# Moving the normalization of a state-space mixer within its schedule: two finishing banks instead of four, an earlier last turn, and fill work placed elsewhere

## The diff under test

The last group's turn goes from step 40 to step 39, and the list is one step shorter. The normalized tiles use PSUM banks 4 and 7 in turn, where they used 4, 7, 5 and 6, and are made in two pairs: the first pair at the end of the step behind the mean, the second at the start of the next one, behind the rests of the first. The transposes wait for the last masked scores instead of for these rests. The early pieces behind tile 39 are spread otherwise, and a small logarithm ahead of the inverse root is left out.

```diff
-SSD_TURN = [10, 20, 30, 40]
-SSD_FILL = [(0, 1, 1), (0, 1, 0), (0, 0, 1), (0, 0, 1), (0, 0, 1), (0, 0, 1), (1, 0, 2)]
+SSD_TURN = [10, 20, 30, 39]
...
-    for n in range(SSD_LAST + 10):
+    for n in range(SSD_LAST + 9):
...
-        if SSD_LAST <= n < SSD_LAST + len(SSD_FILL):
-            tiles = [fill(count) for count in SSD_FILL[n - SSD_LAST]]
+        if n == SSD_LAST:
+            tiles = [[], fill(1), fill(1)]
+        elif SSD_LAST < n < SSD_LAST + 6:
+            tiles = [fill(1), [], fill(1 if n < SSD_LAST + 3 else 2)]
         if conv:
             ev.append(("evict", n - 1, 0))
         if conv and state is not None:
             ev.append(("taps", n - 1, 0))
+        if n - 2 in norm_at:
+            ev += [(what, norm_at[n - 2], part) for what, part in (("rest", 0), ("normed", 1), ("rest", 1))]
...
         if post:
             ev.append(("sum", *post))
-        if n - 1 in norm_at:
-            ev.append(("normed", norm_at[n - 1], 0))
         if conv:
             ev += [("round", n - 1, 0), ("silu", n - 1, 0)]
...
         if n - 1 in norm_at:
-            ev.append(("rest", norm_at[n - 1], 0))
-        if n == SSD_LAST + 7:
+            ev.append(("normed", norm_at[n - 1], 0))
+        if n == SSD_LAST + 6:
             ev += fill(16 - early)
...
     def turn(g, part):                                      # TensorE
             if g == 0:
                 pe.wait_ge(k.s("ssd_decays"), 2)
+            else:
+                pe.wait_ge(k.s("ssd_m"), SSD_R * g)
             pe.wait_ge(k.s("banks_free"), k.evicted(job, ssd_tile(ssd_when(g, 5))))
         for c in ((0, 1), (2,), (3,))[part]:
-            if g and c < 2:
-                pe.wait_ge(k.s("ssd_y_split"), SSD_TG * (g - 1) + c + 3)
...
 def finish_bank(t):
-    return (4, 7, 5, 6)[t]
+    return 7 if t % 2 else 4
...
     def root(g, _):                                         # ScalarE
-        act.activation(b.ea, k.p("eps"), ACT.Ln)
...
-    def normed(g, _):                                       # ScalarE
-        for t in range(SSD_TG):
+    def normed(g, part):
+        for t in (2 * part, 2 * part + 1):
...
-    def normed(g, _):                                       # VectorE
-        dve.wait_ge(k.s("ssd_rstd"), g + 1)
-        dve.wait_ge(k.s("ssd_gated"), SSD_TG * (g + 1))
-        dve.wait_ge(k.s("ssd_m"), SSD_R * (g + 1))
-        for t in range(SSD_TG):
+    def normed(g, part):
+        if part == 0:
+            dve.wait_ge(k.s("ssd_rstd"), g + 1)
+            dve.wait_ge(k.s("ssd_gated"), SSD_TG * (g + 1))
+        for t in (2 * part, 2 * part + 1):
             n = SSD_TG * g + t
+            if part:
+                dve.wait_ge(k.s("ssd_y_split"), n - 1)
...
-    def rest(g, _):                                         # VectorE
-        for t in range(SSD_TG):
+    def rest(g, part):
+        for t in (2 * part, 2 * part + 1):
```

## What the kernel has to compute

```python
y = (y_diag + y_off).reshape(bsz, s, SSD_HEADS, P) + xs.reshape(...) * d_skip[:, None]
y = y.reshape(bsz, s, D_INNER) * jax.nn.silu(z.astype(jnp.float32))
y = _rmsnorm(y.reshape(bsz, s, G, D_INNER // G), ones).reshape(bsz, s, D_INNER) * norm_w
return y.astype(h.dtype) @ w_out          # G = 4 groups
```

## Baseline

| | |
|---|---|
| median of 3 runs | 1830.07 us (1828.48 to 1830.18) |
| profiled execution: time, span of the trace | 1828.48 us, 1826.7 us |
| busy: TensorE, VectorE, ScalarE, GpSimd | 1783.4, 1185.9, 1140.7, 1185.7 us |
| TensorE busy from 480 to 540, 540 to 600 us | 59.04, 59.05 us |
| TensorE busy from 600 to 625, 625 to 650, 650 to 672 us | 24.03, 24.11, 20.95 us |
| TensorE clock granted in these stretches | 1.00 |

### One profiled run, no edit

The page is one execution under the profiler, slowest core; times in us unless marked ns, Lnnn a source line. Parts: engine busy times, 40 slices in busy tenths (PEclk is TensorE's granted clock), DMA queues, the critical chain, the costliest instruction groups (busy, mean ns, idle before and its releaser), DMA issues.

```text
span 1826.7 us, 25423 instructions
## 1 busy us (share of the span) xinstructions
PE 1783.4 (98%) x8912; PEld 1122.1 (61%) x8912; DVE 1185.9 (65%) x1972; ACT 1140.7 (62%) x1601; POOL 1185.7 (65%) x1688
## 2 busy tenths in 40 slices
PE   7989999999999999999999999999999999999999
PEld 3545666655666556666666866666657777566665
DVE  6886777137988755777137956775247887477730
ACT  7978666457877657666464767665543444766642
POOL 6647777875545458777875027778864554487785
PEclk9999999999999999999999999999999999999999
DMA  6324444443223325444443014344432322244443
GB/s 228 115 64 167 150 150 139 164 139 117 73 90 93 93 71 175 148 149 144 159 134 94 24 36 149 140 150 152 148 121 81 93 81 81 93 143 150 146 157 120
DMA packets 64926, 224.80 MB, mean 123 GB/s; under 512 B 7328, under 2 KB 8864, under 8 KB 64544
## 3 DMA queue, kind: packets, MB, share of 16 engines
q1 hardware_dynamic: 64224, 221.69, 36.2%
q10 hardware_dynamic: 576, 1.49, 0.2%
HBM read 221.05 MB, written 2.10 MB: 122 GB/s over the span
## 4 chain that ended last, share of the span: by engine, by line
PE 80%; DVE 9%; ACT 6%; issue 4%; POOL 1%; DMA 1%; SPq 0%; DVEq 0%; ACTq 0%
PE psum L284 23%; PE psum L294 22%; PE psum L326 12%; PE psum L330 11%; PE psum L1718 3%; PE psum L1301 1%; PE psum L2112 1%; DVE psum L1526 1%; ACT w_big L242 1%; PE psum L2095 1%; PE psum L2131 1%; POOL w_rest L258 1%; PE psum L1290 1%; DVE psum L1611 1%; ACT x_big L352 1%
## 5 line engine op out<-in xcount | busy, mean ns | idle before, releaser
L258 POOL TENSOR_TENSOR w_rest<-w_panel,w_big 128x256 bf16<-128x256 f32 (+1 forms) x1674 | 1179.8, 742 | 622.6 <-ACT w_big L242 622.6
L284 PE MATMUL psum<-x_big,w_big 128*128 128x512 f32 x2248 | 656.1, 425 | 12.7 <-ACT x_big L352 11.5
L294 PE MATMUL psum<-x_rest,w_rest 128*128 128x512 bf16 x2248 | 555.3, 382 | 2.2 <-POOL w_rest L258 2.2
L242 ACT ACTIVATE w_big<-w_panel 128x1024 fp32r<-128x1024 f32 (+3 forms) x425 | 422.8, 1019 | 175.3 <-PE psum L330 99.0
L284 PEld LDWEIGHTS psum<-x_big,w_big 128*128 128x128 f32 x2248 | 416.7, 189 | 135.8 <-issue 25.6
L294 PEld LDWEIGHTS psum<-x_rest,w_rest 128*128 128x128 bf16 x2248 | 189.3, 98 | 283.5 <-issue 103.2
L651 DVE SCALAR_TENSOR_TENSOR psum<-ffn_raw,params,psum 128x512 f32<-128x512 f32 x352 | 264.5, 751 | 7.2 <-ACT psum L605 1.0
L643 DVE TENSOR_TENSOR ffn_raw<-psum,rstd 128x512 f32<-128x512 f32 x176 | 121.3, 691 | 141.2 <-PE psum L294 121.3
L605 ACT ACTIVATE psum<-ffn_raw,params 128x512 f32<-128x512 f32 x176 | 137.4, 782 | 101.9 <-DVE ffn_raw L643 101.5
L326 PE MATMUL psum<-g_big,w_big 128*128 128x512 f32 x704 | 199.3, 423 | 0.0
L497 DVE SCALAR_TENSOR_TENSOR x_resid<-psum,x_resid 128x512 f32<-128x512 f32 x64 | 43.8, 689 | 225.2 <-PE psum L330 225.1
(11 more groups left out here) (256 smaller groups left out, 1822.2 us busy)
## 6 DMA issues: line engine op xcount, KB each, us to landing
w_panel<-in_up SPq DMA_DIRECT2D x176, 512.0 KB, 3.4
w_panel<-in_dn SPq DMA_DIRECT2D x64, 448.0 KB, 3.1
w_panel<-in_ssd_in SPq DMA_DIRECT2D x41, 512.0 KB, 3.5
w_panel<-in_dn SPq DMA_DIRECT2D x32, 512.0 KB, 3.4
w_panel<-in_hgrn_in SPq DMA_DIRECT2D x32, 512.0 KB, 3.5
w_panel<-in_lru_in SPq DMA_DIRECT2D x19, 512.0 KB, 3.4
w_panel<-in_ssd_out SPq DMA_DIRECT2D x16, 512.0 KB, 3.5
w_panel<-in_swa_in SPq DMA_DIRECT2D x12, 512.0 KB, 3.5
```

What stands on the lines that cost most here:

```text
L242: act.activation(k.w1[:, slot, lo:words], k.w[:, slot, lo:words], ACT.Copy, scale=(SHIFT - 1) / SHIFT).then_inc(k.s("panel_big"), 1)
L258: rest = pool.tensor_tensor(k.w2[:, slot, a], k.w[:, slot, a], k.w1[:, slot, a].bitcast(F32), ALU.subtract)
L284: pe.matmul(out, k.w1[:, slot, q * m:(q + 1) * m], k.x1[:, q, :], start=q == 0, stop=False)
L294: mm = pe.matmul(out, k.w2[:, slot, q * m:(q + 1) * m], k.x2[:, q, :], start=False, stop=q == DT - 1)
```

## On the chip

Slower: a run takes 1.2% more time than it did.

The changed kernel takes 1851.76 us (median of 4 runs, 1850.28 to 1854.83) against 1830.12 us before: a ratio of 1.0122, 95% interval 1.0104 to 1.0140. It is slower by 1.2%, clear of the spread of the runs though less than 2%. The profiled execution took 1850.15 us with a span of 1848.3 us, 21.6 us more than before.

A forecast was written before the change was run, and what follows sets the result against it. TensorE, busy 59.05 of 60 us in the state-space mixer, was taken to set the time. New waits of 2 x 2.7 + 5 + 5.5 us, less 1 us given back, made 15 us: 1845 us, range 1836 to 1852.

The forecast's parts named there:

- The transposes, said to come 2.7 us later in the middle groups: Third chunk's transposes in groups 1 and 2: start near 563.3, TensorE arriving by 559.4, about 2.7 us later in each.
- Two reasons: Groups 1 and 2: rests wait until about 557.2 behind weight rounding and SiLU; then second pair and rests run in series.
- TensorE's arrival at these transposes, put at 559.4: Third chunk's transposes: TensorE has arrived by 559.4, while they start near 563.3.
- The last group, estimated at 5 us: Group 3: turns a step earlier, but its scaling still stands behind the same normalization; 5 us lost.
- The tail, said to be exposed by 5.5 us: From last mean of squares to last rests: one early piece left as cover instead of six; about 5.5 us exposed.
- 7 us of moved pieces less the 1 us of waiting before: Tail: five early pieces, 7 us, go forward to the head steps; less 1 us TensorE waits there already.
- About 1 us given back in the head steps: Head steps, filled with the moved early pieces: they give back about 1 us.
- The step that failed: Sum over the mixer's new waits: 2 x 2.7 + 5 + 5.5 - 1 = 15 us, giving 1845 us.
- the other outcome: Mixer: ScalarE runs ahead, rests don't wait, earlier turn shortens tail; some 3 us won, 1827 us; faster 0.06.

## Review

### Why the forecast had the holes right and the time too small

The main cause: the change opens four holes in the order of TensorE, which sets the time of this mixer, and TensorE is granted half its clock behind most of them. It waits 3.28, 3.29 and 5.52 us ahead of the third chunk's transposes in the three later groups, and 6.82 us ahead of the output projection. The profiled span grew by 21.6 us.

- **The transposes, said to come 2.7 us later in the middle groups: right.** The waits went from 0.82 to 3.28 and 3.29 us, 2.5 us more each. Two reasons were given. One is ScalarE, which rounds the first normalized pair only behind a weight panel and a SiLU: VectorE waited 2.58 us for it, and with that pair put ahead of them again, alone, the holes shrank by 1.44 us to 1.84 us and the kernel took 1844.35 us. The other is the series of two pairs in two banks. With the whole normalization put back in one go the middle holes fell to 0.74 us and the kernel took 1839.38 us, 12 us less than the changed one: the largest single part of the loss. One reading was off without touching the sum: TensorE's arrival at these transposes, put at 559.4, is 559.79 by the row (560.61 less its wait of 0.82).
- **The last group, estimated at 5 us: right in size, though the estimate had no working.** Its two waits are 0.59 and 5.52 us, against 0.63 and 0.34 before: 5.1 us more. The turn one step earlier has a share of its own: with the normalization in one go it still waits 3.25 us.
- **The tail, said to be exposed by 5.5 us: right.** The projection waits 6.82 us for the last rests, against 1.05 us for a weight panel before: 5.8 us. The forecast's own terms, 7 us of moved pieces less the 1 us of waiting before, give 6. With six early pieces behind the last mean again, alone, the kernel took 1843.68 us, 8 us less than the changed one (ratio 1.0080 against 1.0122).
- **About 1 us given back in the head steps: right.** Before the change TensorE waited 0.27 and 0.61 us for VectorE at 628.73 and 630.18, ahead of the first head steps of the last group. The changed kernel's trace has no such wait there: 0.9 us.
- **The step that failed: the sum took the holes as waiting alone. The multiplications behind them kept the 0.23 us of full speed, and there was no term for the clock.** Behind three of the four holes a matmul took about 0.43 us: a granted clock of 0.50 of full, the lower of the two levels, 1.2 of 2.4 GHz. The 16 matmuls and transposes behind the hole took 2.92 us in the first group, at full clock (0.66 + 0.93 + 0.88 + 0.45), 4.54 us in the second (0.65 + 1.50 + 1.73 + 0.66) and 5.41 us in the last (1.12 + 1.71 + 1.73 + 0.85): 1.6 and 2.5 us lost. At the tail 16 matmuls took 6.45 us (2.08 + 1.73 + 1.71 + 0.93) instead of 3.62 before the change (0.93 + 0.88 + 0.93 + 0.88): 2.8 us lost. That is 6.9 us. With the holes, 2.5 + 2.5 + 5.1 + 5.8 = 15.9 us, and 0.9 us given back, it makes 21.9 us, close to the 21.6 us of the span. The forecast of 15 us is the holes less what was given back; 1851.76 us lies at the upper edge of its range.
- **That idleness is the cause of the half clock** was tried by itself. With 26 useless matmuls in the tail's hole, and nothing else changed, the projection needed 7.49 us for the stretch that took 10.05 behind the idle hole, and 7.25 before the change. This is one trace, but the others side with it: in all three with the tail's hole open (6.82, 6.50 and 6.82 us) the first four products behind it took 2.08 us, and where it was covered or filled they took 0.93 to 1.20. The whole kernel didn't become measurably faster by it (ratio 1.0112, 1.0095 to 1.0129); in the traced execution half clock stood behind the first group's hole as well, which took the win back. The Trainium skill says in "TensorE: Matmul & The Clock Gate", Part 1: The HAM clock gate, that the throttled state is the default and activity releases it; the traces agree, with a clock of 0.54 from 684 to 690 behind 6.82 us of waiting and 1.00 from 687.3 to 691.2 where the hole was kept busy.

The small logarithm that the change leaves out hardly matters: the second group's normalization begins 4.99 us behind its mean (549.81 to 554.80), and began 5.08 us behind it before (546.99 to 552.07).

What the forecast named as the other outcome, ScalarE running far enough ahead, didn't come: the first pair was rounded at 558.95, directly behind the SiLU that started at 558.47, though it had been ready since 556.2 (VectorE's 554.80 + 1.42). The specification table at the head of "TensorE: Matmul & The Clock Gate" in the Trainium skill calls ScalarE's queue a strict FIFO; this row agrees.

Both halves put back, the normalization and the cover, left 1834.59 us (ratio 1.0032): the hole of the earlier turn, with a clock of 0.83 behind it from 620 to 630, and three waits of 0.91 us that the placing of the early pieces in that run made.

### What to carry to other kernels

Where one engine is busy 98% of a stage, cost a schedule change by the holes that it opens in that engine's order: follow the in-order queues of the others up to the next semaphore, and ask what work still stands behind the last reduction to cover its chain. Then price the work behind each hole of TensorE at half clock as well: here about 16 us of holes cost another 7 us. Filler work has a place as well as an amount: the same pieces moved ahead of the operation whose latency they covered lost 0.91 us a step.

### What the runs showed that was not expected

A hole of the same length did not cost the same twice. Behind 3.28 us of waiting in the first group the changed kernel's four transposes took 0.66 us, full clock; in the run with the hole at the tail filled, four transposes behind 3.27 us took 1.11 us, and so they did, with 1.11 and 1.12 us, in the two runs that put early pieces back behind the last mean. Behind 1.84 us in the run with the pair rounded earlier, the clock from 556 to 576 was 0.91, though the same wait in the first group left it at 1.00 from 496 to 516, as did the waits of 0.82 us before the change. So a single trace doesn't tell what a hole of this length costs. The changed kernel's runs spread from 1850.28 to 1854.83 us; whether the half clock, coming and going, makes this spread wasn't shown, and the kernel before spreads as widely over all its runs, from 1827.01 to 1831.62 us.
